# The layer norm of a gating unit, moved from GpSimd to VectorE

### What is the reference?

```python
def layer_norm(x, g, b):
    xf = x.astype(F32)
    mu = jnp.mean(xf, axis=-1, keepdims=True)
    var = jnp.mean(jnp.square(xf - mu), axis=-1, keepdims=True)
    return ((xf - mu) * lax.rsqrt(var + EPS) * g.astype(F32) + b.astype(F32)).astype(x.dtype)

def sgu_mixer(u, v, norm_g, norm_b, w_s, b_s):
    B, S, C = u.shape
    u = jax.nn.gelu(u)
    v = layer_norm(jax.nn.gelu(v), norm_g, norm_b)
    vc = v.reshape(B, S // SGU_CHUNK, SGU_CHUNK, SGU_GROUPS, SGU_CH)
    causal = jnp.tril(jnp.ones((SGU_CHUNK, SGU_CHUNK), dtype=bool))
    ws = jnp.where(causal, w_s, 0.0)
    mixed = jnp.einsum('hts,bnshc->bnthc', ws, vc) + jnp.transpose(b_s)[:, :, None]
    return u * mixed.reshape(B, S, C)
```

### Which lines change?

The six operations that write `v_n` (subtract and multiply, times gain, plus bias, for each of two tiles) leave GpSimd's program and stand in VectorE's, right after the two statistics and ahead of the drain of `cmp_kv`. GpSimd keeps the two inverse roots, and a new semaphore, `sgu_rstd`, tells VectorE of each.

```diff
+        sgu_rstd = sem("sgu_rstd_ready")
...
             for t in range(TT):
                 pool.wait_ge(sgu_stat, t + 1)
                 link(pool.tensor_scalar(stat(("sgu", t), 1), stat(("sgu", t), 1), EPS, None, ALU.add))
-                link(pool.tensor_tensor(stat(("sgu", t), 1), stat(("sgu", t), 1), conc("neg_half")[:, 0:1], ALU.pow))
-            for t in range(TT):
-                link(pool.tensor_scalar(v_n[:, t, :], v_g[:, t, :], stat(("sgu", t)), stat(("sgu", t), 1),
-                                        ALU.subtract, ALU.mult))
-                link(pool.tensor_tensor(v_n[:, t, :], v_n[:, t, :], parc("sgu_g"), ALU.mult))
-                pool.tensor_tensor(v_n[:, t, :], v_n[:, t, :], parc("sgu_b"), ALU.add).then_inc(sgu_normed, 1)
+                pool.tensor_tensor(stat(("sgu", t), 1), stat(("sgu", t), 1), conc("neg_half")[:, 0:1],
+                                   ALU.pow).then_inc(sgu_rstd, 1)
...
                 dve.bn_aggr(stats[:, 2 * STATI[("sgu", t)]:2 * STATI[("sgu", t)] + 2],
                             soft.rearrange("p t a h b -> p (t a h b)")[:, 6 * t:6 * t + 6]).then_inc(sgu_stat, 1)
+            for t in range(TT):
+                dve.wait_ge(sgu_rstd, t + 1)
+                link(dve.tensor_scalar(v_n[:, t, :], v_g[:, t, :], stat(("sgu", t)), stat(("sgu", t), 1),
+                                       ALU.subtract, ALU.mult))
+                link(dve.tensor_tensor(v_n[:, t, :], v_n[:, t, :], parc("sgu_g"), ALU.mult))
+                dve.tensor_tensor(v_n[:, t, :], v_n[:, t, :], parc("sgu_b"), ALU.add).then_inc(sgu_normed, 1)
 
             name = ("cmp_kv",)
             dve.wait_ge(*full(name))
```

### Where does the old version spend its time?

The page is one execution under the profiler, slowest core; times in us unless marked ns, Lnnn a source line. Parts: engine busy times, 40 slices in busy tenths (PEclk is TensorE's granted clock), DMA queues, the critical chain, the costliest instruction groups (busy, mean ns, idle before and its releaser), DMA issues.

```text
span 914.8 us, 14008 instructions
## 1 busy us (share of the span) xinstructions
PE 854.3 (93%) x5870; PEld 757.0 (83%) x5870; DVE 565.2 (62%) x811; ACT 410.6 (45%) x560; POOL 125.8 (14%) x163
## 2 busy tenths in 40 slices
PE   5998999999999999999999978788979899999998
PEld 5996977898789999999768778567758699999996
DVE  4358874646458776776649998563364756555552
ACT  4368333453346444454344552644244544444440
POOL 0143000210110000000108887000000000000000
PEclk9996999999999999999999899899999999999999
DMA  8964345353256655556234424002024167555531
GB/s 282 321 185 162 138 145 178 119 186 133 92 202 202 218 184 185 184 184 187 90 95 135 141 93 139 0 3 93 1 92 138 47 231 230 187 185 188 191 124 47
DMA packets 92346, 135.81 MB, mean 148 GB/s; under 512 B 4435, under 2 KB 76763, under 8 KB 92156
## 3 DMA queue, kind: packets, MB, share of 16 engines
q1 hardware_dynamic: 90428, 129.66, 42.8%
q10 hardware_dynamic: 1120, 2.62, 0.8%
q0 software_dynamic: 736, 2.63, 0.8%
HBM read 133.33 MB, written 1.06 MB: 147 GB/s over the span
## 4 chain that ended last, share of the span: by engine, by line
PE 77%; DVE 12%; ACT 5%; issue 2%; DMA 2%; POOL 1%; SPq 0%; POOLq 0%; DVEq 0%; ACTq 0%
PE work L2104 36%; PE acc L2104 23%; PE work L2060 3%; DVE split_operands L1417 2%; DVE split_extra_slot L1417 2%; PE work L2081 2%; PE work L2699 1%; PE work L2049 1%; DVE arena L1708 1%; PE work L2275 1%; PE work L2097 1%; ACT split_operands L940 1%; DMA weight_ring<-in_w_up 1%; ACT hT L920 1%; PE work L2392 1%
## 5 line engine op out<-in xcount | busy, mean ns | idle before, releaser
L1417 DVE TENSOR_TENSOR split_operands<-weight_ring,split_operands 128x2048 fp32r<-128x2048 f32 x74 | 170.2, 2302 | 104.0 <-ACT split_operands L940 103.5
L2104 PE MATMUL work<-split_operands 128*128 128x256 f32 x1872 | 230.4, 284 | 3.9 <-DVE split_operands L1417 3.9
L2104 PEld LDWEIGHTS work<-split_operands 128*128 128x128 f32 x1872 | 227.6, 192 | 6.6 <-issue 5.4
L2104 PE MATMUL acc<-split_operands 128*128 128x512 f32 x840 | 198.6, 391 | 3.6 <-DVE split_operands L1544 2.5
L940 ACT ACTIVATE split_operands<-weight_ring 128x2048 fp32r<-128x2048 f32 x74 | 141.2, 1910 | 109.1 <-PE acc L2104 46.2
L2104 PEld LDWEIGHTS acc<-split_operands 128*128 128x128 f32 x840 | 155.8, 188 | 36.5 <-DVE split_operands L1544 2.9
L2104 PE MATMUL work<-split_operands,split_extra_slot 128*128 128x256 f32 x1056 | 134.9, 288 | 4.5 <-DVE split_extra_slot L1417 4.4
L2104 PEld LDWEIGHTS work<-split_operands,split_extra_slot 128*128 128x128 f32 x1056 | 132.2, 196 | 6.8 <-issue 5.6
L1417 DVE TENSOR_TENSOR split_extra_slot<-weight_ring,split_extra_slot 128x2048 fp32r<-128x2048 f32 x34 | 78.5, 2309 | 32.7 <-ACT split_extra_slot L940 32.4
L927 ACT ACTIVATE arena<-work 128x512 f32<-128x512 f32 (+1 forms) x71 | 38.5, 548 | 121.6 <-PE work L2104 72.6
L940 ACT ACTIVATE split_extra_slot<-weight_ring 128x2048 fp32r<-128x2048 f32 x34 | 64.9, 1909 | 37.4 <-PE work L2104 14.6
(11 more groups left out here) (317 smaller groups left out, 918.9 us busy)
## 6 DMA issues: line engine op xcount, KB each, us to landing
weight_ring<-in_mlp_w SPq DMA_DIRECT2D x32, 1024.0 KB, 5.3
weight_ring<-in_w_up SPq DMA_DIRECT2D x22, 1024.0 KB, 5.2
weight_ring<-in_w_in SPq DMA_DIRECT2D x20, 1024.0 KB, 6.4
weight_ring<-in_w_down SPq DMA_DIRECT2D x11, 1024.0 KB, 4.9
weight_ring<-in_w_out SPq DMA_DIRECT2D x8, 1024.0 KB, 4.9
weight_ring<-in_w_mk SPq DMA_DIRECT2D x4, 1024.0 KB, 5.6
weight_ring<-in_w_mv SPq DMA_DIRECT2D x4, 1024.0 KB, 5.5
weight_ring<-in_w_mq SPq DMA_DIRECT2D x4, 1024.0 KB, 5.2
```

The lines of the kernel that those rows point to most:

```text
L1417: dve.tensor_tensor(slot[:, 1, :], weights(split_units[i], 2048), slot[:, 0, :], ALU.subtract).then_inc(low_ready, 1)
L2104: ins = pe.matmul(out, lhs(p), rhs(q), start=(start and n == 0), stop=(stop and n == 2))
```

### How fast was the old version?

| what | value |
|---|---|
| median of three executions | 917.3 us (916.72 to 918.09) |
| the profiled execution | 916.72 us, span 914.8 us |
| TensorE matmul busy | 854.3 us, 93% |
| VectorE busy | 565.2 us, 62% |
| ScalarE busy | 410.6 us, 45% |
| GpSimd busy | 125.8 us, 14% |
| share of the chain that ended last: PE, DVE, ACT, POOL | 77%, 12%, 5%, 1% |

### Did it help?

The kernel now needs 0.67% more time.

| | before | after |
|---|---|---|
| median of five executions | 917.3 us (916.72 to 918.44) | 923.5 us (921.49 to 928.99) |
| the profiled execution | 916.72 us, span 914.8 | 920.3 us, span 918.6 |
| VectorE busy | 565.2 us | 567.9 us |
| GpSimd busy | 125.8 us | 120.2 us |
| chain: PE, DVE, ACT, POOL | 77%, 12%, 5%, 1% | 77%, 10%, 5%, 2% |

The ratio is 1.0067, with a 95% interval of 1.0041 to 1.0094: 6.1 us more, 3.8 to 8.6. The spans of the two profiled executions differ by 3.8 us. Fourteen executions of the changed kernel are on record from this comparison, with a median of 923.1 us (920.3 to 929.0).

What follows compares the result with a forecast made beforehand. The prediction took VectorE's own time between 68.6 and 91.6 us as close to the path, with L1455 starting 2.4 us later and all of it carried to the end: 917.3 + 2.4 = 919.7 us, range 918.4 to 921.2.

Steps and rivals of the forecast that it cites:

- The path and the operations moved off GpSimd: GpSimd's last normalized tile ends at 77.48 us, its product is read only at 94.29; ending sooner gains nothing.
- The main cause: Ahead of L1455, VectorE's added work waits for GpSimd's roots until 71.90 us; L1455 starts at 73.1, not 70.68 us.
- The cost of the operations: Six VectorE operations ahead of L1455 at 0.35 us each, with dependent waits about 1.1 us per tile of three.
- carrying the 2.4 us to the end: No slack of that size until 91.62 us, then TensorE work releases the loads; the whole 2.4 us reaches the end.
- the base: The unchanged kernel's time to which the delay was added: 917.3 us.
- The rival of the prediction: Later start absorbed before 91.6 us between score matmuls and VectorE's evictions; about 917.5 us; chance 0.22 for within 0.2%.

### Why was the prediction right in its mechanism and too low in its size?

**The path and the operations moved off GpSimd: right.** The forecast was that GpSimd's six operations end long before their product is needed, so that taking them off gains nothing. With the six left out on both engines the kernel took 918.6 us, 1.0001 of the kernel before.

**The main cause: right.** The kernel is slower because the six operations, standing ahead of a drain on the path, wait for GpSimd's roots past the time in which VectorE was idle anyway. The forecast was just this, that VectorE, working in program order, would wait for GpSimd's roots and drain the compressed keys late. The changed kernel's trace has VectorE idle for 2.04 us behind its statistics, ended by GpSimd's root, then 2.50 us of normalizing, and the drain at 73.22 instead of 70.68 us, where 73.1 was forecast. Three runs bear this out. With the six on VectorE and GpSimd's own six kept, the time was 1.0052 of before (1.0033 to 1.0071). With the wait for the roots taken away (another number in the root's place) and the same six on VectorE, it was 1.0008 (0.9983 to 1.0033), with a local delay of 0.6 us in place of about 2. With twelve more operations it was 1.0078, 7.2 us, and the next weight product came 5.9 us later. Here and below the local delay is the added time from the end of VectorE's statistics to the weight product behind the scores, 23.07 us in the trace of the kernel before.

**The cost of the operations: a little low.** They were put at 0.35 us each, about 2.2 us for six, from unlinked multiplies of the same shape. The reading was of a row of eight in 2.77 us, and that is their spacing: each of the eight took 0.42 us too, and the next one started about 0.34 us behind it. The six took 0.41 to 0.43 us each, the ones that wait for their own predecessor started some 0.46 us behind it, and it was 2.50 us in all. The forecast delay of 2.4 us came out as 2.4 and 2.6 us at the drain and as 1.9 and 2.1 us at the next weight product, in the two traces of the changed kernel.

**The step that failed: carrying the 2.4 us to the end, to 919.7 us, as if nothing else moved, with a range up to 921.2.** The first comparison gave 6.1 us more (3.8 to 8.6), a median of 923.5 us. Two things stand in its place.

First, the base. The prediction took three executions between 916.72 and 918.09 us for the kernel's steadiness. In 51 later executions, on two chips, the unchanged kernel had medians of 918.6 and 918.7 us and went from 914.6 to 925.2. The changed kernel, timed again against 23 of these, was 3.4 us slower (1.5 to 5.3), with a median of 922.3 us; the prediction's sum on a base of 918.7 gives 921.1. From the weight product behind the scores to the end, where no instruction differs, the profiled execution of the kernel before took 823.2 us, two of the changed kernel 824.9 and 826.0, the one with the six on both engines 827.7, the one with spare matmuls in TensorE's pause 821.8, and the one with the largest delay, twelve operations more, 822.1 us. That part moves by microseconds with no relation to the size of the delay, and a range of 2.8 us had no room for it.

Second, TensorE's clock behind its pause, a term that the sum left out without a reason. The change lengthens that pause from 1.68 to 4.09 us. Where the same six operations were added about 100 us later, the trace has the low clock level behind a pause of 4.06 us, in place of pauses of 1.06 and 0.52: 16 transposes took 3.45 us in place of 1.91, and the 2.74 us of added work became 3.5 us at the next weight product, which is about the measured 3.7 us (1.6 to 5.8).

At the change itself the two first traces show no such loss, since the scores ran at the low level before too. But in one trace with the pause still at 1.68 us (the six left out on both engines) they began at the full level, and the stretch that the local delay is counted in took 21.67 us and not 23.07. In none of the five traces with a pause of 2.67 us or more that nothing filled did they begin at the full level. Against 21.67 us the local delays would be 3.3 and 3.5 us for the changed kernel, 3.8 with the six on both engines and 7.3 with twelve more; measured were 6.1 (3.8 to 8.6) and 3.4 (1.5 to 5.3), 4.8 (3.0 to 6.5) and 7.2 us (4.9 to 9.4). Only the interval of the first comparison then lies wholly above its local delay. Against 23.07 us, three of these times exceed their delays of 1.9 to 2.4 us by 1.3 to 4.2 us. In how many executions the kernel before has its scores at the full level no run shows, so how much of the excess is this, and how much is medians that drew high, stays open.

The means of the granted clock point the same way: 0.970 before, 0.967 after, which would be worth 0.003 times 919 us, at most 2.8 us (an estimate, as if all TensorE time were on the path). The sequence of levels in later stages differed as well: 580 to 620 us was granted 0.91 before and 0.85 after, 455 to 480 us 0.93 before and 1.00 after. The Trainium skill, on the page "TensorE: Matmul & The Clock Gate", Part 1, says that the monitor behind the gate runs freely and does not restart with the kernel, so that the same kernel measures differently from run to run. The traces agree as far as the same code goes at one level in one execution and at the other in the next, as the first 13 score matmuls behind the same pause, in 2.09 us and in 1.17.

**The rival of the prediction, that the late start is absorbed before the next weight product: wrong.** Some 0.5 us of it was absorbed (2.4 and 2.6 us at the drain, 1.9 and 2.1 at the product), and the rest arrived.

### What carries over to other kernels?

Before work is moved to a faster engine, look at what it waits for there and what stands behind it in program order: 2.5 us of work would have nearly fitted into VectorE's idle time, but its input came from the end of GpSimd's queue, and the wait held up a drain on the path. It matters, too, whether the delay lengthens a pause of TensorE: where a pause grew to 4.06 us, the low clock behind it made up some 1.5 of the 3.5 us by which the next weight product came late. Work whose result is needed 18 us later (at 90.4 us, with its input there at 71.9) belongs behind such a drain, or its input ahead of the other engine's bulk work; neither order was tried here. When a kernel's own executions spread by several microseconds, a change of 2 us needs a range that holds this spread, and the local delay is best read between two marks of one execution.

### What did the hardware show that was not expected?

- A VectorE operation that takes 0.42 us took 1.01 us (70.15 to 71.16 us) when it started beside a GpSimd addition of 128x512 that ran from 69.74 to 71.00 us. In the kernel with the six on both engines the same operation took 0.53 us (at 72.24 us) beside GpSimd's subtract and multiply, which ran from 71.91 us and took 1.41 us itself, where the next one took 1.22. The Trainium skill, "GPSIMD Engine Reference", section 1, says that GpSimd shares its SBUF interfaces with VectorE and that they contend when a VectorE instruction runs in a 2-port mode or has two SBUF inputs. These two durations agree with a contention, but no trace shows the mode; the VectorE multiply with two SBUF inputs beside that same GpSimd operation (72.80 us) kept its 0.42 us. The timeline of GpSimd in the kernel without the wait:

```profile
69.74 1.26 POOL L823 TENSOR_TENSOR arena<-arena 128x512 f32<-128x512 f32 x1
```

- The same clock level is not granted to the same code each time. The first 13 matmuls of the scores took 2.09 us in the trace before and 1.17 us in that of the kernel without the six, both behind a pause of 1.68 us.
- More granted clock was not less time. With the pause filled by spare matmuls the mean clock of 12 executions was 0.972 against 0.967 for the unfilled kernel on the same chip, yet the ratios to before were 1.0032 and 1.0037. The fill ran 1.6 us past the start that the scores would have had, and then VectorE's drains and not TensorE's matmuls paced the scores: TensorE waited 1.43 us for VectorE in a stage where it had waited 0.16:

```profile
88.12 4.87 PE L2280 MATMUL work<-arena 64*128 64x512 f32 x12 [1.43 <-DVE arena L1483]
```
